# A two-block transformer with mixture of experts: norms split by token half, experts gathered pair by pair, twelve places for expert weights

## What was changed

Three groups of edits. (1) The last four chunks of `wo0` and the last two of `down0` are computed for the context first and then for the latent tokens (`halved`), and each norm is split the same way (`n1c`, `n1l`, `n2c`, `n2l`); the first pair of `gu0` is computed plainly, with 8 products, context first; `v1` moves ahead of `q1` and `k1`; the mask is added to the attention bias by VectorE, no longer by GpSimd. (2) The tokens of each pair of experts are gathered within the loop, one pair ahead, instead of all at the start, and the gates are built from a row of token numbers. (3) The router reads tokens that are scaled by the norm weight alone, the root being applied in the softmax and in the copy; logits go straight to the token-major layout. The expert ring has 12 places, each released by its own condition.

```diff
-EXPERT_SLOTS = 8
+EXPERT_SLOTS = 12
...
-        Stage("wo0", ("wo0", 0), 8, 8, "D"),
-        Stage("gu0", ("gu0", 0), 2 * FC, 2 * FC, "AD"), Stage("down0", ("down0", 0), 16, 8, "D", WIDE),
+        Stage("wo0", ("wo0", 0), 4, 4, "D"), Stage("wo0h", ("wo0", 4), 4, 8, "D", halves=4),
+        Stage("gu0", ("gu0", 0), 2 * FC, 2 * FC, "AD", plain=1), Stage("down0", ("down0", 0), 12, 6, "D", WIDE),
+        Stage("down0h", ("down0", 12), 4, 4, "D", WIDE, halves=2), Stage("v1", ("wqkv1", 16), 8, 8, "A", share=(4, 4)),
...
+        memo0 = st["memo"].u0
+        ring_needs = []
+        for j in range(6):
+            over = [i for i in range(SLOTS) if (memo0 + i) % SLOTS * WIDE < (j + 1) * DOUBLE
+                    and (memo0 + i) % SLOTS * WIDE + UNIT > j * DOUBLE]
+            ring_needs.append((memo0 + max(over) + 1, j))
+        ring_needs.sort()
+        expert_ring = [expert_ring[j] for _, j in ring_needs]
+        expert_ring = [halves[:, 0].rearrange("p k t -> p (k t)"), aux[:, 3072:5120]] + expert_ring\
+            + [work[:, 0:DOUBLE], xn_flat[:, 0:DOUBLE], xn_flat[:, DOUBLE:2 * DOUBLE],
+               halves[:, 1].rearrange("p k t -> p (k t)")]
...
                         elif n == 0:
-                            sp.wait_ge(s_nD, NORM["n2"]["nd"])
+                            sp.wait_ge(s_nD, NORM["n2l"]["nd"])
                         elif n == 1:
-                            sp.wait_ge(s_used, u0)
+                            sp.wait_ge(s_osb, JOBS["mla"][3])
+                        elif 2 <= n < 8:
+                            sp.wait_ge(s_used, ring_needs[n - 2][0])
+                        elif n == 8:
+                            sp.wait_ge(s_part, NORM["nmoe"]["n"] + 1)
+                        elif n == 9:
+                            sp.wait_ge(s_moe, 2)
                         elif n == EXPERT_SLOTS - 1:
                             sp.wait_ge(s_seed, 1)
...
+                if s.plain:
+                    early, late = slice(0, CTX), lat
+                    plain(0, 0, early, NORM["n1c"]["a0"])
+                    norm_sums("n1l")
+                    plain(1, 1, early, middle=lambda: norm_stat("n1l"))
+                    first(1)
+                    norm_bc("n1l")
+                    second(1)
+                    plain(0, 0, late, NORM["n1l"]["a0"])
+                    plain(1, 1, late).then_inc(s_used, 2)
...
+            def halved(s, rhs, nk, between):
+                n = s.halves
+                parts = s.units // n
+                for j in range(2 * n):
+                    c = j % n
+                    bank_free(s, 0, j)
+                    for part in range(parts):
+                        landed(s.u0, 0, c * parts + part)
+                        for k in range(nk // parts):
+                            kk = part * (nk // parts) + k
+                            mm = pe.matmul(ps[:, bank(s, j), 0:LAT], ring[:, slot(s.u0, c * parts + part), k * P:(k + 1) * P],
+                                           rhs(kk, j // n), start=kk == 0, stop=kk == nk - 1)
...
-            norm_whole("n1")
-            seven(st["gu0"], (s_nA, NORM["n1"]["a0"] + 1), mod_steps({8: 3, 17: 4}, {9: 3, 18: 4}))
+            halved(st["wo0h"], lambda k, later: xn[:, k, lat if later else slice(0, CTX)], KC,
+                   {(4, 0): lambda: norm_sums("n1c"), (5, 0): lambda: norm_stat("n1c"), (6, 0): lambda: norm_bc("n1c")})
+            seven(st["gu0"], between=mod_steps({9: 3, 18: 4}, {10: 3, 19: 4}))
...
-            norm_whole("n2")
-            rows(st["q1"], lambda k: xn[:, k, lat], LAT, ready=(s_nA, NORM["n2"]["a0"] + 1))
+            halved(st["down0h"], lambda k, later: hid[:, k, lat if later else slice(0, CTX)], FC,
+                   {(2, 0): lambda: norm_sums("n2c"), (2, 1): lambda: norm_stat("n2c"), (3, 0): lambda: norm_bc("n2c")})
+            def value_steps():
+                steps = {(0, k): lambda k=k: pe.wait_ge(s_nA, NORM["n2c"]["a0"] + k + 1) for k in range(KC)}
+                steps[1, 0] = lambda: norm_sums("n2l")
+                steps[1, 3] = lambda: norm_stat("n2l")
+                steps[2, 0] = lambda: pe.wait_ge(s_nA, NORM["n2l"]["a0"] + 8)
+                return steps
+            tokens(st["v1"], lambda k, q: xn[:, k, q * P:(q + 1) * P], 4, lambda c: norm_bc("n2l") if c == 1 else None,
+                   value_steps())
+            rows(st["q1"], lambda k: xn[:, k, lat], LAT)
...
+            norm_sums("nmoe")
+            for q in range(2):
+                for k in range(KC):
+                    if q == 0:
+                        pe.wait_ge(s_nD, N["n0"] + k + 1)
+                    if q == 0 and k == 4:
+                        norm_stat("nmoe")
+                    mm = pe.matmul(ps[:, 7, NE * q:NE * q + NE], N["dst"][:, k, q * P:(q + 1) * P], wr[:, k, 0:NE],
+                                   start=k == 0, stop=k == KC - 1)
+            mm.then_inc(s_moe, 1)
...
+            def gathered(choices):
+                for k in range(KC):
+                    for q in range(2):
+                        mm = pe.matmul(ps[:, 6, k * 2 * CAP:(k + 1) * 2 * CAP], hs[:, q, k * P:(k + 1) * P], choices[:, q, :],
+                                       start=q == 0, stop=q == 1)
+                return mm
             pe.wait_ge(s_sel, 1)
+            gathered(sel[:, :, 0:2 * CAP]).then_inc(s_moe, 1)
...
-                product(i, base, 0, lambda k, e: xe[:, k, e * CAP:(e + 1) * CAP],
-                        between=other_tokens if pair == 0 else None)
...
+                if not last:
+                    pe.wait_ge(s_psel, i + (pair + 1))
+                    gathered(pair_sel).then_inc(s_gath, 1)
```

More of the change, by code:

```diff
@@ L68, with __init__ @@
     readers = []
-    def __init__(self, name, weights, units, chunks, owner, width=UNIT, share=None):
+    def __init__(self, name, weights, units, chunks, owner, width=UNIT, share=None, halves=0, plain=0):
         self.name, self.weights, self.units, self.chunks, self.owner, self.width = (
             name, weights, units, chunks, owner, width)
-        self.share = share
+        self.share, self.halves, self.plain = share, halves, plain
     def raises(self, c):
+        if self.halves:
+            n = self.halves
+            return ("chunk", self.k0 + c + 1) if c < n else ("used", self.u0 + (c - n + 1) * self.units // n)
         if self.share is None:
@@ L119, in plan @@
         s.m0 = pairs
-        pairs += s.chunks // 2 if s.owner == "AD" else 0
+        pairs += s.chunks // 2 - s.plain if s.owner == "AD" else 0
         a += {"A": s.chunks, "D": 0, "AD": s.chunks // 2}[s.owner]
@@ L391, in diffusion_moe_kernel @@
             na += nk if m is not None else 0
-            NORM[name].update(nd=nd, na=na)
+            later = name in ("n1l", "n2l")
+            NORM[name].update(nd=nd, na=na, later=later, s0=nsq[later], cond=0 if name in ("n1c", "n2c") else 1)
+            nsq[later] += nk
         MODS = [(0, 0), (0, 3), (1, 0), (1, 3)]
@@ L466, in later_done, with order @@
         def later_done(s, m):
-            return (s_late, m + 1) if s.name == "gu0" else (s_freeD, s.d0 + m + 1)
+            return (s_late, m) if s.name == "gu0" else (s_freeD, s.d0 + m + 1)
+        def order(s, m):
+            return s.m0 + m - s.plain
         def rope_bank(c):
@@ L686, in first @@
                         pe.wait_ge(s_freeA, s.a0 + m - 1)
-                    elif s.name != "gu0":
+                    elif s.plain:
+                        pe.wait_ge(s_freeD, s.d0)
+                    else:
                         pe.wait_ge(s_freeA, s.a0)
@@ L697, in second @@
                     gate, up, p1, p6, p7, p4, p5 = parts(m)
-                    pe.wait_ge(s_p1sb, s.m0 + m + 1)
+                    pe.wait_ge(s_p1sb, order(s, m) + 1)
                     for k in range(4, KC):
@@ L709, in others @@
                     landed(s.u0, 0, 2 * m + 1)
-                    if m == 0:
-                        pe.wait_ge(s_tsum, list(token_sums).index(s.name) + 1)
-                    pe.wait_ge(s_wsum, s.m0 + m + 1)
+                    if m == s.plain:
+                        pe.wait_ge(s_tsum, 2 * list(token_sums).index(s.name) + 1)
+                    pe.wait_ge(s_wsum, order(s, m) + 1)
+                    if s.plain and m == 2:
+                        pe.wait_ge(s_freeD, s.d0 + 1)
                     product(m, p6, S2, lambda k: T2[:, k, :])
+                    if m == s.plain:
+                        pe.wait_ge(s_tsum, 2 * list(token_sums).index(s.name) + 2)
                     product(m, p7, up[:, 0:512], lambda k: T3[:, k, :]).then_inc(s_pq, 1)
-                    if m >= 2:
+                    if m >= 2 + s.plain:
                         pe.wait_ge(*later_done(s, m - 2))
@@ L725, in last @@
                     S1, S2, S4 = weight_sums[s.name][m % 2]
-                    pe.wait_ge(s_up, s.m0 + m + 1)
+                    pe.wait_ge(s_up, order(s, m) + 1)
                     for k in range(4):
@@ L730, in last, with plain @@
```

(182 more changed lines are left out.)

200 lines of the change are left out of this document (106 added, 94 removed).

## The computation

```python
for i in range(2):                       # block 1, both token sets; the context ends after i == 0
    xn, xc = modulate(rmsnorm(h, ...)), modulate(rmsnorm(hc, ...))
    y, yc = diff_attention(xn, xc, ...) if i == 0 else neighbourhood_attention(xn, xc, ...)
    h = h + g_m * y                      # wo0
    h = h + g_f * swiglu(modulate(rmsnorm(h, norm_ffn[i]), sh_f, sc_f), w_gate_up, w_down)
    # hc the same way when i == 0
x = rmsnorm(h, norm_final)
# block 2 ... convolution, attention, memory attention, then:
h = rmsnorm(x, norm_moe)
aff = softmax(h @ w_router)                                  # 256 x 16
gates, idx = lax.top_k(swapaxes(aff, 1, 2), 32)              # 16 x 32
xg = h[idx]
a = silu(xg @ w_gate) * (xg @ w_up)                          # 16 experts, 1024 x 1024 each
x = x + scatter_add(idx, (a @ w_down) * gates)
return rmsnorm(x, norm_final_2)
```

## Baseline

| what | value |
|---|---|
| median of 3 runs | 2170.7 us |
| profiled execution: own time, span | 2169.08 us, 2167.3 us |
| PE busy | 1928.1 us (89%) |
| VectorE, ScalarE, GpSimd busy | 768.7, 299.6, 85.5 us |
| share of the chain that ended last | PE 75%, DMA 17%, VectorE 5% |
| moved by DMA | 422.64 MB, mean 195 GB/s |

### One profiled run, no edit

One profiled execution on the slowest core, in us unless ns is written; L12 is line 12 of the kernel. 1 busy time (PEld: TensorE's weight loads), 2 busy tenths in 40 slices (PEclk: granted clock), 3 DMA queues, 4 the chain that ended last, 5 costly groups with the idle time before them and its releaser, 6 DMA issues.

```text
span 2167.3 us, 22077 instructions
## 1 busy us (share of the span) xinstructions
PE 1928.1 (89%) x8678; PEld 1277.4 (59%) x8678; DVE 768.7 (35%) x1425; ACT 299.6 (14%) x703; POOL 85.5 (4%) x123
## 2 busy tenths in 40 slices
PE   8999999899999998998999999999998876556665
PEld 5585463588886445844788888886887411111111
DVE  6697684576853413207321102125122300000001
ACT  2200370210110001006200000014001200000000
POOL 1011000000000123000000000000000000000000
PEclk9999999999999999999999999999999988888787
DMA  9465202254443573311354534441472799999996
GB/s 356 156 223 167 106 1 78 68 179 152 159 159 108 185 162 92 98 58 39 98 154 148 180 129 137 154 143 54 155 261 108 298 414 422 422 421 423 421 422 290
DMA packets 86014, 422.64 MB, mean 195 GB/s; under 512 B 9840, under 2 KB 9968, under 8 KB 60912
## 3 DMA queue, kind: packets, MB, share of 16 engines
q1 hardware_dynamic: 70416, 364.10, 45.2%
q0 software_dynamic: 15520, 57.45, 7.9%
HBM read 420.47 MB, written 2.95 MB: 195 GB/s over the span
## 4 chain that ended last, share of the span: by engine, by line
PE 75%; DMA 17%; DVE 5%; issue 1%; ACT 1%; SPq 0%; DVEq 0%; ACTq 0%
PE ps L650 35%; PE ps L672 8%; DMA hT<-in_up 6%; PE ps L790 5%; DMA hT<-in_down 5%; DMA hT<-in_gate 4%; PE ps L1129 4%; PE ps L692 3%; PE ps L702 3%; PE ps L728 3%; PE ps L848 3%; PE ps L719 2%; PE ps L881 2%; PE ps L905 2%; DVE small L1762 1%
## 5 line engine op out<-in xcount | busy, mean ns | idle before, releaser
L650 PE MATMUL ps<-big,ring 128*128 128x256 f32 (+1 forms) x1088 | 313.9, 450 | 11.4 <-DMA ring<-in_memkv 9.9
L650 PE MATMUL ps<-xn,ring 128*128 128x256 f32 (+1 forms) x1376 | 310.3, 386 | 5.2 <-ACT xn L1241 3.7
L650 PEld LDWEIGHTS ps<-xn,ring 128*128 128x128 f32 x1376 | 261.1, 191 | 53.9 <-issue 13.5
L650 PEld LDWEIGHTS ps<-big,ring 128*128 128x128 f32 x1088 | 207.4, 191 | 115.5 <-issue 84.0
L1129 PE MATMUL ps<-ring,aux 128*32 128x512 f32 x768 | 156.7, 737 | 83.1 <-DMA ring<-in_up 31.1
L2006 DVE TENSOR_TENSOR work<-work,ps 128x512 f32<-128x512 f32 x8 | 8.3, 1040 | 419.1 <-PE ps L1129 419.1
L650 PE MATMUL ps<-aux,ring 128*128 128x257 f32 x704 | 153.4, 380 | 0.0
L650 PEld LDWEIGHTS ps<-aux,ring 128*128 128x128 f32 x704 | 133.6, 190 | 19.1 <-issue 0.4
L1129 PEld LDWEIGHTS ps<-ring,aux 128*32 128x32 f32 x768 | 32.5, 120 | 169.9 <-issue 169.9
L1602 DVE SCALAR_TENSOR_TENSOR aux<-aux,scond 128x1024 f32<-128x1024 f32 x94 | 115.2, 1277 | 4.3 <-DMA aux<-in_ada 4.3
L790 PE MATMUL ps<-ring,xn 128*128 128x512 f32 x256 | 111.5, 593 | 2.1 <-issue 2.1
(11 more groups left out here) (276 smaller groups left out, 2238.1 us busy)
## 6 DMA issues: line engine op xcount, KB each, us to landing
ring<-in_gate SPq DMA_DIRECT2D x48, 1024.0 KB, 14.9
ring<-in_up SPq DMA_DIRECT2D x48, 1024.0 KB, 15.3
ring<-in_gu SPq DMA_DIRECT2D x88, 512.0 KB, 3.5
ring<-in_down SPq DMA_DIRECT2D x42, 1024.0 KB, 15.6
aux<-in_ada POOLq DMA_DIRECT2D x80, 512.0 KB, 4.9
ring<-in_wqkv SPq DMA_DIRECT2D x48, 512.0 KB, 4.1
ring<-in_down SPq DMA_DIRECT2D x32, 704.0 KB, 4.1
ring<-in_win SPq DMA_DIRECT2D x44, 512.0 KB, 3.4
```

Of the source, the lines that this page charges most:

```text
L650: mm = pe.matmul(ps[:, bank(s, c), 0:T], ring[:, slot(s.u0, j), k * P:(k + 1) * P], rhs(kk), start=kk == 0, stop=kk == nk - 1)
```

## Timing with the edit

New time over old: 0.9851, so faster.

The kernel after the change takes 2136.61 us (median of 4 runs, 2133.06 to 2142.56), the one before in the same comparison 2168.61 us. The ratio is 0.9851, with a 95% interval of 0.9817 to 0.9885: 32 us less.

The account below looks back on a forecast made before the run. TensorE was taken to bound the kernel up to the routing, the expert weight stream at 420 GB/s from about 1722 us. Gains of 7, 6 and 18 us sum to 31 us, giving 2140 us, range 2125 to 2156.

Parts of the forecast that it names:

- First norm: At n1, before the gate/up stage: halving hides most of an 8.8 us TensorE gap, less one extra product; gain 7 us.
- Second norm: At n2, after the down projection: 12 us of TensorE idle, about 5 us of waiting left; gain 6 to 7 us.
- a wait would stay: At n2, the third tile of v1 still waits for scaled and shifted latent tokens, 5 us after the broadcast.
- Expert stream: From memo to the end: twelve units instead of fourteen less two early ones land before the first place frees; gain 18 us.
- two end points: End of the expert weight stream: 2147 us before the change, 2129 us with twelve places released one by one.
- a shorter routing: Between memo and the experts: routing loses some steps, so the first product frees a place at 1699 us in old time.
- the gather lies on an idle TensorE: In the expert loop: gathering falls on a TensorE that is idle 40% of that time; no cost was put on it.
- The forecast way to the other side: In the expert loop: per-pair chain and late latent norms add 5 us on each of eight pairs; about 2182 us; slower 0.03.

## Review

### Why the prediction was right, and which terms were off

**The main cause.** The forecast was 2140 us, in two parts: 13 us from norms that no longer stop TensorE, 18 us from a stream of expert weights that gets ahead; 2136.61 us were measured. Both mechanisms hold. The norms' edits alone took the kernel from 2169.9 to 2153.82 us, the expert edits alone to 2151.27 us, and both together gained 32 us. In the traces 13.5 of 30.0 us are gained ahead of the projection memo (the last one before the experts' routing), where TensorE is the limit, and 16.5 us behind it, where the DMA is. That the norms' part comes out at 13.5 us for 13 forecast is partly luck: one norm gained 2 us more than its term, the other 2 us less.

**First norm: forecast 7 us, measured 9.1 us.** The right mechanism, a little undersized. The gate/up stage ends at 672.01 us, before at 681.10 us. The forecast set 8.8 us, in which TensorE waited for the norm, against one product more in the new order (1.7 us). It also named some 2 us by which the first products behind the norm were slow, but left them out of the sum; 8.8 + 2 - 1.7 is the 9.1 us measured. Before, TensorE's granted clock was 0.66 in the 8.8 us and 0.63 in the 5.8 us of those products. The norm's sums, root and broadcast now run while TensorE has other products, and the granted clock from 386 to 425 us is 1.00 where it was 0.87. The only wait left there is 1.0 us. It stands ahead of the last products of the second gate/up pair and is for a sum that VectorE forms for the scheme of seven products, not for the norm:

```profile
PE ps L764 <- DVE big L1785: 1.0, 1, 1.0
```

(The waits of PE from 335 to 700 us after the change: who waits for whom, us in all, times, the longest.)

**Second norm: forecast 6 to 7 us, measured 4.4 us.** The forecast took 12 us to be lost before, and 5 us of waiting to be left. The step that a wait would stay was right: in v1, the value projection that now comes first, TensorE still waits for the scaled and shifted latent tokens, 4.0 us.

```profile
PE ps L848 <- ACT xn L1325: 4.0, 1, 4.0
```

(The same view of the kernel after the change, 820 to 985 us.) The sum left out two things. One is TensorE's own work for the context norm, which stood in the idle time before and now stands between products: the down projection with it takes 155.9 us (672.01 to 827.87 us), without it 153.6 us (681.10 to 834.66 us). The other is that the wait costs more than its length: in the 5.8 us behind it the granted clock is 0.52, and the 96 matmul instructions of v1 that follow take 44.23 us, where at their pace before the change (55.19 us for 128) they would take 41.4.

**Expert stream: forecast 18 us, measured 16.5 us in the traces.** The step was that the end is set by how many of the 184 loads of expert weights (1 MB each) are in when the first expert product frees a place: 12 in place of 8, each 2.5 us. At the first product the DMA has moved 14.8 MB since the start of memo, before 10.5 MB, that is 12 loads and 8 beside two early ones. Over equal times from the start of memo, the lead is 4.6 MB after 57 us, or 10.8 us at 424 GB/s. Another 2.4 MB, or 5.6 us, come in the 20 us behind, in which the DMA now runs at 424 GB/s; before it ran at 306, while the gathering of all the other tokens slowed the first pair down. From the start of memo the last load lands 17.8 us sooner than before, for 18 forecast. The forecast's two end points (2147 and 2129 us in the time of the kernel before) were each some 3 us early, where 2150.2 and 2132.4 us were measured, and the errors cancel. The missing 1.3 us lie behind the last load: the scatter of the last pair took 5.51 us at a granted clock of 0.67, before 3.71 us at 1.00. In the traces of the other kernels it took 3.71 to 6.19 us, 3.71 with the expert edits alone; why its clock differs stays open.

**What the forecast did not see: the places carry the whole of this gain.** It counted a shorter routing beside them. The first product does come 4.2 us sooner after the start of memo (52.5 for 56.7 us), yet with 8 places in place of 12, and all else of the change left in, the kernel took 2157.39 us, 21 us more than with 12 and no less than with the norms' edits alone (2153.82 us). The last load says the same: it lands 509.5 us after the start of memo with 8 places, 487.3 us with 12, and 505.1 us in the kernel before. Half of the 21 us is the smaller stock at the first product (4.6 MB, 10.8 us). The larger part of the rest is a second hole in the stream, 8.7 us long, after the first pair's gate and up products. The gather for the next pair, the products with the early down loads and the scatter (a pair's tokens put into the output sums) follow there, and for 22.7 us no place comes free. When the gather was cut to 2 of its 16 products, the hole shrank to 2.5 us, the last load landed at 502.3 us, and the kernel with 8 places took 2152.29 us, while the kernel with 12 places stayed where it was (2139.12 us). So with 8 places the new routing and the gathering pair by pair gain nothing that the runs show. What the gathering does is to free the buffers in which all four new places lie: before the change two of them held the gathered tokens of all pairs, one their choices and one their gates. The new places in turn hide the gather. The forecast's sentence that the gather lies on an idle TensorE is true with 12 places and false with 8.

**Releasing place by place** is not what counts either: with all six places over the weight ring waiting for the end of memo the kernel took 2140.23 us, 3.6 us more in the medians and within the spread of the runs, because the DMA then fills the routing's time (409 GB/s in place of 276).

**The forecast way to the other side**, 5 us of waits on each of eight pairs, did not come: from 1736.5 us to the last load the DMA moves 417 to 422 GB/s. (The forecast put that way at 2182 us; its own terms, 2140 and eight times 5, give 2180.)

### What to carry to other kernels

Where a stream of weights sets the end, count what has landed when the first place comes free, and then every stretch in which no place comes free: here four places more, at 2.5 us a load, were worth 21 us because they served both. An edit that adds work to such a stretch (here the gather) can look free or cost its full length depending on the number of places, so the two have to be tried together. A norm between two stages that TensorE bounds can be hidden in good part by splitting the tokens in halves. What stays is the norm's own matrix products, which then stand in line, and any wait that is left, with the slower clock behind it (here 4.0 us of waiting and 2.8 us after it).

### What the runs showed of the hardware

The same 32 gather instructions (16 products) took 3.79 us in the routing and 7.09 us in the first pair, where TensorE, in the 8 us before, had waited 2.5 us for a load and 2.0 us for VectorE and ScalarE. The table by stage of the two stretches after the change:

```profile
1679.06:1682.85 3.79, 3.79 (x33) 3.72 (x33) 0.46 (x1) 0.00 (x0) 0.00 (x0) 1.00 0.80 281
1704.50:1711.60 7.10, 7.09 (x36) 6.97 (x40) 0.00 (x0) 0.00 (x0) 0.00 (x0) 0.50 1.01 420
```

The granted clock (PEclk) is 1.00 in the first, the higher of its two levels (2.4 GHz), and 0.50 in the second, the lower (1.2 GHz). The seven gathers in the loop took 47.1 us in sum, 6.7 us each, so an estimate of the gather by its time in the routing is little more than half of what it costs in the loop. In the Trainium skill, "TensorE: Matmul & The Clock Gate" (Part 1: The HAM clock gate) says that the array is held at half rate until activity releases it; the trace agrees, with 0.50 in this stretch.

From 1688.5 us to the last load the stream ran at 414 to 424 GB/s, at a DMA share of 1.00 to 1.01. In the Trainium skill, "HBM Reference" (Specifications) says that a core that streams alone measures about 425 GB/s, bounded by its 16 DMA engines; the trace agrees, with 422 GB/s at a DMA share of 1.01.
